# Hybrid attention and delta-rule block on 8 cores: order and form of the first loads, and the order of the first roots and fills

**Trace summary.** How to read it: one execution, slowest core, us unless ns; L and a number is a source line. 1 busy time by engine, 2 the same in 40 slices (tenths; PEclk the granted TensorE clock), 3 DMA queues, 4 the chain that set the end, 5 groups by cost and what they waited for, 6 DMA issues and landing times.

```text
span 661.8 us, 11226 instructions; the slowest of 8 cores (650.6 to 661.8 us)
## 1 busy us (share of the span) xinstructions
PE 606.6 (92%) x4469; PEld 547.9 (83%) x4469; DVE 456.7 (69%) x710; ACT 303.3 (46%) x631; POOL 148.7 (22%) x103
## 2 busy tenths in 40 slices
PE   1587999999999999999999999957779999999888
PEld 1577899999999999999999999947567788888543
DVE  2861357788888799999999999427168656656510
ACT  4844533466867653223433323134574666463500
POOL 0342016334533113322335325010003000000000
PEclk9999899999999999999999999977699879999999
DMA  8958009958567653885453545854904442294910
GB/s 201 279 43 207 0 26 266 279 143 208 160 190 219 205 165 94 159 212 166 118 162 104 145 124 183 276 155 136 247 15 105 104 104 76 60 313 156 340 48 32
DMA packets 138903, 103.04 MB, mean 156 GB/s; under 512 B 38364, under 2 KB 127308, under 8 KB 138780
## 3 DMA queue, kind: packets, MB, share of 16 engines
q1 hardware_dynamic: 121588, 82.04, 47.0%
q10 hardware_dynamic: 17264, 20.29, 8.7%
HBM read 80.04 MB, written 22.00 MB: 154 GB/s over the span
## 4 chain that ended last, share of the span: by engine, by line
PE 79%; issue 7%; ACT 4%; DMA 4%; DVE 2%; POOL 2%; SPq 2%; DVEq 0%; POOLq 0%; ACTq 0%
PE bank L97 15%; PE bank L88 13%; PE bank L89 13%; PE bank L90 12%; PE bank L1306 3%; PE bank L1355 2%; PE bank L1270 2%; PE bank L693 2%; PE bank L1335 2%; PE bank L1348 2%; PE bank L680 2%; PE bank L1434 2%; PE bank L1412 1%; PE bank L1395 1%; DMA xt<-in_x_hist 1%
## 5 line engine op out<-in xcount | busy, mean ns | idle before, releaser
L88 PE MATMUL bank<-h_high,w_high 128*128 128x352 f32 (+3 forms) x600 | 197.5, 329 | 3.0 <-DVE h_low L258 3.0
L89 PE MATMUL bank<-h_low,w_high 128*128 128x352 f32 (+3 forms) x600 | 192.9, 321 | 0.0
L90 PE MATMUL bank<-h_high,w_low 128*128 128x352 f32 (+3 forms) x600 | 192.5, 321 | 0.0
L88 PEld LDWEIGHTS bank<-h_high,w_high 128*128 128x128 f32 (+1 forms) x600 | 112.5, 187 | 5.2 <-issue 3.2
L89 PEld LDWEIGHTS bank<-h_low,w_high 128*128 128x128 f32 (+1 forms) x600 | 112.2, 187 | 0.5
L90 PEld LDWEIGHTS bank<-h_high,w_low 128*128 128x128 f32 (+1 forms) x600 | 112.2, 187 | 0.2
L905 DVE SCALAR_TENSOR_TENSOR early_free<-early_free,cw 128x1040 f32<-128x1040 f32 x48 | 84.6, 1762 | 14.3 <-ACT early_free L784 13.0
L746 ACT ACTIVATE early_free<-bank 128x352 f32<-128x352 f32 (+3 forms) x77 | 32.1, 448 | 98.4 <-PE bank L90 87.6
L588 POOL CAST w_high<-w_raw 128x1024 fp32r<-128x1024 f32 x24 | 28.1, 1171 | 203.9 <-PE bank L90 203.9
L590 POOL TENSOR_TENSOR w_low<-w_raw,w_high 128x1024 fp32r<-128x1024 f32 x24 | 65.7, 2738 | 2.0
L97 PE MATMUL bank<-own_raw,h_own 128*128 128x256 f32 x256 | 57.9, 379 | 0.0
(11 more groups left out here) (221 smaller groups left out, 975.7 us busy)
## 6 DMA issues: line engine op xcount, KB each, us to landing
own_raw<-in_w_in SPq DMA_DIRECT2D x22, 1024.0 KB, 8.9
w_raw<-in_w_in SPq DMA_DIRECT2D x24, 512.0 KB, 8.9
y_dram<-early_free ACTq DMA_DIRECT2D x16, 576.0 KB, 3.5
branch_space<-y_dram SPq DMA_DIRECT2D x18, 512.0 KB, 5.6
early_free<-grow_dram SPq DMA_DIRECT2D x8, 576.0 KB, 7.9
U_dram<-early_free ACTq DMA_DIRECT2D x8, 576.0 KB, 3.7
xt<-in_x_hist SPq DMA_DIRECT2D x8, 512.0 KB, 7.4
branch_space<-U_dram SPq DMA_DIRECT2D x8, 512.0 KB, 7.7
```

Of the source, the lines that this page charges most:

```text
L88: nc.tensor.matmul(out, w_high, x_high, start=(k == 0), stop=False)
L89: nc.tensor.matmul(out, w_high, x_low, start=False, stop=False)
L90: last = nc.tensor.matmul(out, w_low, x_high, start=False, stop=(k == len(ws) - 1))
```

**Starting point.**

| | before |
|---|---|
| median of three runs | 664.23 us |
| profiled execution, its own time | 663.62 us |
| span of its slowest core | 661.8 us |
| granted TensorE clock, cores | 0.961 to 0.973 |
| PE busy | 606.6 us (92%) |
| DVE busy | 456.7 us (69%) |
| ACT busy | 303.3 us (46%) |
| DMA packets | 138903, 103.04 MB |

**Computes.**

```python
h = rms_norm(x, norm_w)                 # x: (1040, 1024), 16 meta tokens first
p = h @ w_in                            # all projections
(qa, ka, va, za, qi, ki, wi, qb, kb, vb, zb, bb, ab, ga, gb) = split_columns(p)
# branch a: score = sum_h wi * relu(qi_h . ki), top 256 keys, softmax attention
ya = (sparse_attention(qa, ka, va, qi, ki, wi, rel_bias, ...) * silu(za)) @ w_proj_a
# branch b: depthwise convolution over 4 taps, silu, gated delta rule
qkv = causal_depthwise_conv_silu(concat([qb, kb, vb]), conv_w)
yb = (rms_norm(gated_delta_rule(...)) * silu(zb)) @ w_proj_b
return x + (sigmoid(ga) * ya + sigmoid(gb) * yb) @ w_out
```

**Modification.** All token tiles are loaded ahead of the first block of query weights (`load_own(0)`), with the first feature's weights behind the fifth tile. The table of constants is loaded in two parts, the identity first. The norm weights come as 8 rows of 128 and the convolution weights as 96 rows of 128, and TensorE turns both; the convolution weights thus become a fill, `("cw",)`. The convolution load waits until the loop has weighted its last tile. The mask is loaded later, behind `load_own(3)`. A root of one column is taken before the data is there, and the first tile's root stands ahead of the second tile's square. In the list of fills `small` 0 stands ahead of `qi` 0 and 1; of the three early fills only the first is issued inside the loop now, the others behind it.

```diff
@@ on_sync of the normalization
         load(0)
-        sp.dma_start(consts[:], const_tab).then_inc(consts_in, 16)
+        sp.dma_start(consts[:, 0:P], const_tab[:, 0:P]).then_inc(consts_in, 16)
         load(1)
-        with nc.allow_non_contiguous_dma(reason="norm_w by partition"):
-            sp.dma_start(nwT[:], norm_w.rearrange("l (k p) -> p (l k)", p=P)).then_inc(nw_loaded, 16)
-        load(2)
+        sp.dma_start(nw_rows[:], norm_w.rearrange("l (k p) -> (l k) p", p=P)).then_inc(nw_loaded, 16)
+        for j in range(2, 5):
+            load(j)
+        weights.load_feature(sp, 0)
+        for j in range(5, NT):
+            load(j)
         weights.load_own(sp, 0)
-        load(3)
-        weights.load_feature(sp, 0)
-        for j in range(4, NT - 1):
-            load(j)
+        sp.dma_start(consts[:, P:], const_tab[:, P:]).then_inc(normed.consts, 16)
         weights.load_own(sp, 1)
-        load(NT - 1)
@@ on_scalar
+        act.wait_ge(warm_ready, 1)
+        nc.scalar.activation(warm[:], warm[:], ACT.Sqrt)
         square(0)
+        take_root(0)
         square(1)
-        take_root(0)
...
-            if t == 5:
+            if t == 8:
                 early_fills.scalar(act, 0)
-                early_fills.scalar(act, 1)
-            if t == 8:
-                early_fills.scalar(act, 2)
+        early_fills.scalar(act, 1)
+        early_fills.scalar(act, 2)
@@ on_vector
         average(0)
-        average(1)
         invert(0)
...
+            if t == 0:
+                dve.wait_ge(nw_turned, 1)
+                nc.vector.tensor_copy(nwT[:], tr[3][:, 0, 0:KD]).then_inc(nw_ready, 1)
+                average(1)
@@ on_tensor
+        pe.wait_ge(nw_loaded, 16)
+        nc.tensor.transpose(tr[3][:, 0, 0:KD], nw_rows[:], ident[0:KD, 0:KD]).then_inc(nw_turned, 1)
...
-            if t in (2, 3, 6):
-                early_fills.tensor(pe, {2: 0, 3: 1, 6: 2}[t])
+            if t == 6:
+                early_fills.tensor(pe, 0)
+        early_fills.tensor(pe, 1)
+        early_fills.tensor(pe, 2)
@@ Plan
-        fills = [("qi", 0), ("qi", 1), ("small", 0), ("small", 1), ("qi", 2), ("qi", 3), ("small", 2), ("small_turned",)]
+        fills = [("small", 0), ("qi", 0), ("qi", 1), ("small", 1), ("qi", 2), ("qi", 3), ("small", 2), ("cw",), ("small_turned",)]
@@ on_sync of the projections
-        sp.dma_start(mask[:], mask_tab).then_inc(mask_in, 16)
-        with nc.allow_non_contiguous_dma(reason="per-feature weights on partitions"):
-            for k in range(CONV):
-                sp.dma_start(cw[:, k], conv_w[0, k].rearrange("(f p) -> p f", p=P)).then_inc(cw_loaded, 16)
+        sp.wait_ge(normed.weighted, 2 * NT)
+        sp.dma_start(cw_rows, conv_w[0].rearrange("k (f p) -> (k f) p", p=P)).then_inc(cw_loaded, 16)
 
         load_feature(3)
         load_own(2)
         load_own(3)
+        sp.dma_start(mask[:], mask_tab).then_inc(mask_in, 16)
@@ fill, take
+        elif what == "cw":
+            pe.wait_ge(cw_loaded, 16)
+            last = nc.tensor.transpose(out[:, 0:CONV * 3 * H], cw_rows, ident[0:CONV * 3 * H, 0:CONV * 3 * H])
...
+        elif what == "cw":
+            dst, src = cw[:].rearrange("p k f -> p (k f)"), src[:, 0:CONV * 3 * H]
```

More of the change, by code:

```diff
@@ L146, in __init__ @@
         self.xt, self.xn, self.junk = sb("xt", [P, X_RING, D]), sb("xn", [P, 2, D]), sb("junk", [P, D])
-        self.h, self.nwT = sb("h", [P, 2, 4, P]), sb("nwT", [P, KD])
+        self.h, self.nwT, self.nw_rows = sb("h", [P, 2, 4, P]), sb("nwT", [P, KD]), sb("nw_rows", [KD, P])
+        self.warm = sb("warm", [P, 1])
         self.ssq, self.mean, self.root, self.rstd = (sb(n, [P, NT]) for n in ("ssq", "mean", "root", "rstd"))
@@ L162, in normed_tokens @@
     rows_of = lambda j: tile_rows(TILE_ORDER[j])
-    nw_loaded, consts_in = sem("nw_loaded"), sem("consts_in")
+    nw_loaded, consts_in, warm_ready, nw_turned, nw_ready = (
+        sem(n) for n in ("nw_loaded", "consts_in", "warm_ready", "nw_turned", "norm_w_ready"))
+    nw_rows, warm = space.nw_rows, space.warm
     squared, mean_ready, root_ready, rstd_ready = (
@@ L198, in on_gpsimd @@
     def on_gpsimd(pool):
+        nc.gpsimd.memset(warm[:], 1.0).then_inc(warm_ready, 1)
         for m in range(0, 2 * NT, 2):
@@ L275, in on_vector @@
                                         ALU.mult).then_inc(scaled, 1)
+            if t == 0:
+                dve.wait_ge(nw_turned, 1)
+                nc.vector.tensor_copy(nwT[:], tr[3][:, 0, 0:KD]).then_inc(nw_ready, 1)
+                average(1)
             if t == 1:
-                dve.wait_ge(nw_loaded, 16)
+                dve.wait_ge(nw_ready, 1)
             if t >= 1:
@@ L307, in on_tensor @@
             pe.wait_ge(scaled, t + 1)
+            if t == 1:
+                pe.wait_ge(nw_ready, 1)
             for g in range(2):
@@ L418, in __init__ @@
             sem(n) for n in ("weighted", "high_ready", "low_ready", "low_by_dve", "own_ready"))
+        self.consts = sem("other_consts_in")
 class Weights:
@@ L485, in projections @@
     stage, cw, top8 = space.stage, space.cw, space.top8
+    cw_rows = arena[0:CONV * 3 * H, 0:P]
     grow = arena[:, 0:E * NT * P].rearrange("p (s t i) -> p s t i", s=E, t=NT)
@@ L683, in fill @@
             pe.wait_ge(decay_dve, 5)
+            pe.wait_ge(normed.consts, 16)
             flat = gates[:].rearrange("p t h -> p (t h)")
@@ L777, in weigh_first @@
             if c == 0:
-                act.wait_ge(cw_loaded, 16 * CONV)
+                read(act, ("cw",))
             if c >= Y:
@@ L975, in on_vector @@
         decay_end()
-        dve.wait_ge(cw_loaded, 16 * CONV)
+        read(dve, ("cw",))
         rounds = 0
```

**Effect.** New time over old: 0.990, so faster.

The changed kernel takes 658.65 us beside 664.23 us before it. The ratio of its runs to those of the kernel before is 0.990, with a 95% interval of 0.9875 to 0.9924: 5.0 to 8.3 us less out of 664. In some executions the cores of one die show a lower granted clock than the others and the kernel takes longer; these are left out of every ratio, though not of the medians. On another chip the changed kernel had a ratio of 0.9883 (0.985 to 0.9915).

The account below looks back on a forecast made before the run. The normalization loop bounds the kernel up to 46 us, TensorE behind it. Loop with query fills 4.0, convolution turn -0.3, key-copy wait 2.7 and clock 1.5 sum to 7.9 us less: 656.3 us, range 651.5 to 661.0.

Parts of the forecast that it names:

- The loop: Normalization loop at the start: tokens first and table ahead bring the fourth tile's scale from 20.9 to 16.5 us, 4.4 us gained.
- The root's table and the order of the first root: ScalarE at the start: root's table loaded only after the second square, 1.28 us; loading it ahead counted within the 4.4 us.
- The query fills in the gap: Two query fills leaving the loop, 3.3 us, fit nearly into TensorE's 2.97 us wait for the low half; 4.0 us remain.
- The turn of the convolution weights: Added TensorE work turning the convolution weights, claimed to cost about 0.3 us.
- the key copy in time: Index-key copy before the first index products: with convolution weights as 96 rows it lands in time despite the mask, minus 2.7 us.
- 1.5 us of clock behind it: First eight index products, 6.15 us against 2.72 for the next eight: 1.5 us comes back if the wait before them goes.
- The other side that I named: Query fills behind the loop and mask ahead of the key copy move wait and low clock: some 5 us back, 665 us.

**Why the prediction was near in its time and wrong in one of its steps.**

The main cause of the measured gain of 5.0 to 8.3 us is that the normalization loop gets its fourth and fifth token tile earlier and so reaches its first fill 5.4 us earlier, as the mean of eight cores (35.23 to 29.80 us). With only the order of the loads put back, and the table of constants whole again, 4.6 us of this were lost, and the kernel's ratio to the one before rose from 0.990 to 0.997. That gain reaches the end only because two other parts of the change clear the way: with the convolution weights loaded by element again, and all else as changed, the ratio was 0.9998 and nothing was left, and with the query fills moved out of TensorE's wait for the loop it was 1.0002. These three kernels ran on another chip than that of the 0.990, each beside the kernel before.

Point by point:

- **The loop, forecast 4.4 us earlier at the fourth scale; measured 5.6 in the mean of the cores (21.55 to 15.91).** The mechanism was right: tokens late behind 1 MB of weights. The size was taken from the one core that the page shows, whose scale stood at 20.9 us before, while others stood at up to 22.9.
- **The root's table and the order of the first root.** I walked the loop with both parts at once and didn't part them. The first scale came 2.1 us earlier through them, but the third tile's tokens land no earlier, and with the roots put back the first fill starts only 0.16 us later, which is within the scatter of executions.
- **The query fills in the gap, forecast to cost 0.4 us there; measured 0.36** (the time between the two small fills went from 4.88 to 5.24 us). Missed was what they do besides. Before, that gap held a wait of 2.97 us, and on seven of eight cores the fill behind it ran partly at the half clock, 5.4 to 6.6 us. With the gap filled it takes 3.94 us everywhere, 1.6 us less in the mean. With the gap left open the half clock came back on six of eight cores.
- **The turn of the convolution weights, forecast 0.3 us; measured 0.25 us.**
- **The step that failed: the key copy in time, minus 2.7 us, and 1.5 us of clock behind it.** The prediction held that the convolution weights by element push the weights behind them, and so the copy of the index keys, back, and that as 96 rows they would be gone in a moment. In the mean TensorE was held for 0.96 us before and 1.08 after, and for 1.95 in a second execution of the changed kernel. The faster loop isn't the reason: with the old order of the loop's loads, the small columns turned 4.5 us later and the wait was 1.08 us again. Ahead of the copy stands the fourth block of query weights, 1 MB, which SyncE can't issue before TensorE ends its last query fill (6.0 us of waiting in the queue on every core, until 49.47 us on the slowest), and now the mask of 520 KB. The engines were nearly idle from 50 to 51 us (14 GB/s), so what held the copy was issued only 4.6 us before it; no run moves the fourth block, and with the mask moved behind the copy 0.75 us were left. The rows, too, were not gone in a moment: SyncE held them for 8.7 to 10.5 us, until the loop had weighted its last tile, with all later loads behind them. No run takes that wait out.
- **The size of that step was also one core's.** The 2.72 us stood on the slowest core; one other waited 2.20 us, and three had no wait. The first index products of 6.15 us, with the clock of 0.68, stood on the slowest core alone, and in the mean they gave back 0.4 us, not 1.5. That core had turned its small columns at 56.55 us, up to 4.2 us ahead of the others, as its second small fill had the full clock. Whether being early made its wait isn't shown: the one that waited 2.20 us turned them at 60.61.
- **The other side that I named** (the mask ahead of the key copy keeps the wait alive and costs 5 us and more) was right that the wait stays, and wrong in its price. With the mask behind the copy TensorE was held for 0.75 us, and the ratio was 0.987 beside 0.988 for the changed kernel on the same chip, within their intervals.

The forecast for the stretch was 7.9 us and the profile shows 7.1 at the decay product (5.6 in the second execution). Thus a sum of 4.0 - 0.3 + 2.7 + 1.5 came out near one of 5.4 - 0.4 + 1.6 + 0.4 and small change: the missing 2.7 was made up by the larger loop and by the clock that the filled gap keeps. That the time came out near was in this part luck. The 656.3 us forecast lie 2.4 us below the measured median. Part of that may be the end of the execution, as in the profiled one, where two cores, the slowest among them, had a granted clock of about 0.8 on the last tenth of their span.

On loads by element the Trainium skill (DMA: Bandwidth & Descriptors, Rules for kernel authors) says that a last dimension that isn't contiguous lowers to one descriptor per element and should be rearranged. By that rule the four loads are 12,288 descriptors for 48 KB. The traces agree: as rows there are some 13,000 packets fewer (the norm weights, 1,024 elements, are among them), and with the loads by element in the changed kernel SyncE issued them for 12 us and the engines moved 25 GB/s from 38 to 50 us, with the weights waiting behind them.

On the table load the Trainium skill (ScalarE: Activation LUTs, What ACT_TABLE_LOAD costs) gives about 1283 ns. The trace agrees with 1.28 us; no more than 0.16 us of it reached the first fill.

What stays open: how much time the mask's place is worth, what the norm weights as rows and the split table give (neither was put back alone), whether the old order of the roots costs more than its 0.16 us in the loop (0.9945 stands beside 0.990 and 0.988 with touching intervals), and why the first index product comes 5.2 to 8.6 us after the issue of the key copy on cores that run the same program.

**What to carry to other kernels.**

A wait read on the slowest core may be that core's alone: read the same event on all cores before it goes into a sum. When a stage is made faster, ask what stood just behind the old critical path. Here the convolution weights by element cost about 0.3 us while the loop was slow (from the turn of the small columns to the decay product 22.86 us before, and 22.57 with rows and the old order of loads), and would have eaten all of the gain once it was fast. Before a wait for a DMA goes into a sum, ask which load stands just ahead of it and what that load waits for. TensorE work put into the wait of 3 us paid twice here, since it also kept the clock of the fill behind it.

**What the runs showed of the hardware that I had not expected.**

The granted clock of a core can differ from its neighbours' late in an execution. The windows of core 3, after the change, and then of core 1 of the same die:

```profile
600.00:620.00 20.00, 18.54 (x61) 10.14 (x61) 7.06 (x13) 8.17 (x18) 0.00 (x0) 0.81 0.85 286
620.00:640.00 20.00, 18.24 (x39) 8.01 (x38) 2.77 (x4) 1.19 (x2) 0.00 (x0) 0.76 0.00 0
```

```profile
620.00:640.00 20.00, 18.15 (x49) 8.32 (x48) 2.77 (x4) 1.20 (x2) 0.00 (x0) 1.00 0.01 5
```

Cores 2 and 3 took 580 us from the decay product to the end, the other six 573.5 in the mean. The profiles of the six experiments show nothing of it from 560 to 640 us. The Trainium skill (TensorE: Matmul & The Clock Gate, Seeing it yourself) tells of a peak-current limit that takes a whole die to 13/16 of its clock. The 0.81 agrees with that ratio; that the whole die goes there doesn't agree with the 1.00 of core 1.

The other surprise is in the profile itself. At the first small fill after the change, on core 3, the matmuls have the pace of the half clock, while the window says 1.00:

```profile
32.18 0.49 PE L88 MATMUL bank<-h_high,w_high 128*88 128x352 f32 x1
...
33.06 0.49 PE L88 MATMUL bank<-h_high,w_high 128*88 128x352 f32 x1
```

```profile
30.00:40.00 10.00, 10.00 (x64) 9.60 (x63) 7.72 (x15) 4.04 (x8) 3.84 (x3) 1.00 0.41 106
```

Three matmuls take 0.88 us there and 0.48 from 35.08 us on. So the column alone doesn't show the half clock there; the pace of equal matmuls does.
